# A decoder trunk with gathered expert rows: two rows of each eight of the second table added by VectorE instead of one

## The chip, the cores and the metric
The kernel runs on one core of a Trainium2 chip. The metric is the device time of one execution in microseconds (us), lower is better. Before the change it is 1583.67 us, the median of 3 runs (1582.08 to 1583.99).

## What is computed
A trunk of two layers over 256 tokens of width 1024, in float32: a gated short convolution, then stick-breaking attention, each followed by a PEER expert layer. The PEER layer is where the time goes. Cut to it:

```python
def one_chunk(xc):                                  # 128 tokens
    q = (xc @ w_query).reshape(C, 8, 2, 128)        # 8 heads
    s = jnp.einsum('chpd,hpnd->chpn', q, subkeys)
    s1, i1 = lax.top_k(s[:, :, 0], 16)
    s2, i2 = lax.top_k(s[:, :, 1], 16)
    cand = (s1[..., :, None] + s2[..., None, :]).reshape(C, 8, 256)
    top_s, top_c = lax.top_k(cand, 16)              # 16 experts of 16384 for a token and head
    idx = ...
    gate = jax.nn.softmax(top_s, axis=-1)
    act = jax.nn.gelu(jnp.einsum('chkd,cd->chk', u_tbl[idx], xc), approximate=False)
    return jnp.einsum('chk,chkd->cd', gate * act, v_tbl[idx])
```

Each of 256 tokens needs 8 x 16 rows of 4 KB from each of two tables (`peer_u` and `peer_v`), in both layers.

## The kernel before
The 128 tokens of a chunk lie on the 128 partitions. The work is cut into 32 steps `n` (2 layers x 2 chunks x 8 heads), each step into 2 groups `g` of 8 experts a token, so there are 64 groups. One gather brings one expert row for each of the 128 tokens: 128 x 4 KB, 524,288 bytes. A group takes 8 gathers of the first table into the slots `u_row[0..7]` and 8 of the second into `v_row[0..7]`. There is one buffer of each slot: the gather of row `j` of a group is issued when row `j` of the group before it has been used.

What each engine does with a group:
- GpSimd (POOL) issues the 16 gathers in order, the eight of the first table (L582), then the eight of the second (L597). Ahead of each it waits for its slot. It takes the row numbers from the tile `expert` in SBUF.
- VectorE (DVE) makes the eight dot products of the `u` rows with the normed token (L1414). The other input of a dot product, `xn_near`, lies in PSUM. Then it makes the eight coefficients (L1433), in which ScalarE's gelu is an input. After the first group of a step it finds the experts of the next step (`find_experts`, L1352 to L1390).
- ScalarE (ACT) turns each coefficient into a 128 x 128 diagonal matrix (L1067).
- TensorE (PE) multiplies diagonal and `v` row and sums rows 0 to 6 of each group in PSUM, in `sums` (L749). After 16 groups, VectorE adds `sums` to the stream `h` (L1423).
- Row 7 goes another way: VectorE adds it, times its coefficient, to `h` (`add_row`, L1405). It does so late, among the dot products of the following group, ahead of the fifth (L1411). The inputs of this instruction, `v_row` and `h`, both lie in SBUF.

Each engine works its own program in order, so nothing behind an instruction that waits can start. GpSimd has one list of gathers: a wait for the slot of row 7 also holds back all the gathers of the next group.

The dense work (convolution, attention, queries, scores) is laid by hand between the groups of the steps 0 to 24. SyncE's queue (SP) brings its weights over the same DMA engines. The steps 26 to 29 run in a loop without dense work (`looped_pairs`, and on the other engines as well), and the last two steps follow. The very last group is treated apart: its rows 0 to 3 go to TensorE and its rows 4 to 7 to VectorE at the end (L1623), before and after the change.

Of the kernel before, what the change touches and what calls it, by code (L numbers as in the profile page):

```python
# [40 lines left out]
GROUP = 8  # L41


def trunk(nc, x, norm_mix, norm_ffn, conv_w_in, conv_kernel, conv_w_out, norm_kv, w_kv,
# [11 lines left out]
    STEPS = LAYERS * NH  # L56
    GROUPS = TOPK // GROUP
# [4 lines left out]

    NB = D // COLS
    BY_DVE = GROUP // 2
    BY_PE = GROUP - 1
    PE_ROWS = GROUPS * BY_PE
    SLOTS = HEADS * GROUPS
    fills, FILL = [], {}
# [254 lines left out]
    with ExitStack() as ctx:  # L323
# [215 lines left out]
        @block.gpsimd  # L539
        def _(pool):  # L540
            nc.gpsimd.memset(ident[:], 0.0).then_inc(consts, 1)
            nc.gpsimd.memset(keep[:], 1.0).then_inc(consts, 1)
            nc.gpsimd.memset(hide[:], 0.0).then_inc(consts, 1)
            nc.gpsimd.memset(later[:], -1.0).then_inc(consts, 1)
            nc.gpsimd.memset(minus1[:], -1.0).then_inc(consts, 1)
            nc.gpsimd.iota(iota[:], pattern=[[1, TOPK]], base=0, channel_multiplier=0).then_inc(consts, 1)
            pool.wait_ge(consts, 6)
            nc.gpsimd.affine_select(out=ident[:], in_=ident[:], compare_op=ALU.not_equal, fill=1.0, base=0,
                                    pattern=[[-1, P]], channel_multiplier=1).then_inc(consts, 1)
            nc.gpsimd.affine_select(out=keep[:], in_=keep[:], compare_op=ALU.is_gt, fill=0.0, base=0,  # L550
                                    pattern=[[1, P]], channel_multiplier=-1).then_inc(consts, 1)
            nc.gpsimd.affine_select(out=hide[:], in_=hide[:], compare_op=ALU.is_gt, fill=MASKED, base=0,
                                    pattern=[[1, P]], channel_multiplier=-1).then_inc(consts, 1)
            nc.gpsimd.affine_select(out=later[:], in_=later[:], compare_op=ALU.is_ge, fill=0.0, base=0,
                                    pattern=[[-1, P]], channel_multiplier=1).then_inc(consts, 1)

            u_table = peer_u.rearrange("l e d -> (l e) d")
            v_table = peer_v.rearrange("l e d -> (l e) d")

            def early_weights_used(row):  # L560

                held = [m for m in range(len(blocks)) if w_slot[m] == W_RING + row // 2]
                if held:
                    wait_freed(pool, held[-1])
                    pool.sem_inc(slot_clear, 1)

            def gather_pair(i):

                for b in range(2):
                    n = 2 * i + b  # L570
                    pool.wait_ge(expert_ready, n + 1)
                    pool.sem_inc(slot_clear, 1)
                    for g in range(GROUPS):
                        for j in range(GROUP):
                            if not (isinstance(n, int) and n == 0 and g == 0):

                                pool.wait_ge(dot_done, GROUP * (GROUPS * n + g - 1) + j + 1)  # L577
                                pool.sem_inc(slot_clear, 1)
                            elif j % 2 == 0:
                                early_weights_used(j)  # L580
                            k = g * GROUP + j
                            pool.indirect_dma_start(  # L582
                                u_row[j], None, u_table,
                                bass.IndirectOffsetOnAxis(ap=expert[b][:, k:k + 1], axis=0)).then_inc(u_landed[j], 16)
                        for j in range(GROUP):
                            k = g * GROUP + j
                            if isinstance(n, int) and n == 0 and g == 0:
                                if k % 2 == 0:
                                    early_weights_used(U_SLOTS + k)
                            else:  # L590

                                if j < BY_PE:
                                    pool.wait_ge(v_used, PE_ROWS * n + BY_PE * (g - 1) + j + 1)
                                else:
                                    pool.wait_ge(v_added, GROUPS * n + g)
                                pool.sem_inc(slot_clear, 1)
                            pool.indirect_dma_start(  # L597
                                v_row[j], None, v_table,
                                bass.IndirectOffsetOnAxis(ap=expert[b][:, k:k + 1], axis=0)).then_inc(v_landed[j], 16)

            gather_pair(0)
            with pool.Fori(1, STEPS // 2) as i:
                gather_pair(i)
# [3 lines left out]
        def _(pe):  # L607
# [132 lines left out]
            def combine(n, b, g, end=TOPK):  # L740

                first = isinstance(n, int) and n % HEADS == 0
                if g == 0 and first and n:
                    pe.wait_ge(chunk_added, n // HEADS)
                for k in range(g * GROUP, min(end, g * GROUP + BY_PE)):
                    pe.wait_ge(diag_ready, PE_ROWS * n + BY_PE * g + k % GROUP + 1)
                    pe.wait_ge(v_landed[k % V_SLOTS], 16 * (GROUPS * n + g + 1))
                    for half in range(2):
                        last = nc.tensor.matmul(sums[:, half, :], diag[:, k % GROUP, :],  # L749
                                                v_row[k % V_SLOTS][:, half * 512:(half + 1) * 512],  # L750
                                                start=(first and k == 0), stop=(k % GROUP == BY_PE - 1),
                                                skip_group_check=True)
                    last.then_inc(v_used, 1)

# [239 lines left out]
        def _(act):  # L994
# [57 lines left out]
            def weigh(n, b, g, part=None):  # L1052

                js = range(GROUP) if part is None else range(part * GROUP // 2, (part + 1) * GROUP // 2)
                ks = slice(g * GROUP + js.start, g * GROUP + js.stop)
                act.wait_ge(dot_done, TOPK * n + ks.stop)
                nc.scalar.activation(gelu[b][:, ks], dots[b][:, ks], ACT.Gelu).then_inc(gelu_done, 1)  # L1057
                if part == 1:
                    return
                act.wait_ge(coef_ready, GROUPS * n + g + 1 + (part or 0))  # L1060
                for j in js:
                    k = g * GROUP + j
                    if j == BY_PE:
                        continue
                    if not (isinstance(n, int) and n == 0 and g == 0):
                        act.wait_ge(v_used, PE_ROWS * n + BY_PE * (g - 1) + j + 1)
                    nc.scalar.activation(diag[:, j, :], ident[:], ACT.Copy, scale=coef[b][:, k:k + 1]).then_inc(diag_ready, 1)  # L1067
# [216 lines left out]
        def _(dve):  # L1284
# [111 lines left out]
                done_near[0] += 1  # L1396
                need(mark(nc.vector.tensor_copy(xn_near[:, :, :].rearrange("p a d -> p (a d)"), xn[:, :])))

            def add_row(n, b, g, chunk):

                dve.wait_ge(v_landed[BY_PE], 16 * (GROUPS * n + g + 1))
                dve.wait_ge(coef_ready, GROUPS * n + g + 1)
                if not (isinstance(n, int) and n + g == 0):
                    dve.wait_ge(v_added, GROUPS * n + g)
                nc.vector.scalar_tensor_tensor(out=h[:, chunk, :], in0=v_row[BY_PE], scalar=coef[b][:, g * GROUP + BY_PE:(g + 1) * GROUP],  # L1405
                                               in1=h[:, chunk, :], op0=ALU.mult, op1=ALU.add).then_inc(v_added, 1)

            def dot_group(n, b, g, js=range(GROUP), late=None):
                for j in js:
                    k = g * GROUP + j  # L1410
                    if late and j == GROUP // 2:  # L1411
                        add_row(*late)
                    dve.wait_ge(u_landed[j], 16 * (GROUPS * n + g + 1))
                    nc.vector.scalar_tensor_tensor(out=u_row[j], in0=u_row[j], scalar=1.0,  # L1414
                                                   in1=xn_near[:, :, :].rearrange("p a d -> p (a d)"),
# [3 lines left out]
            def add_chunk(n, chunk, rows=PE_ROWS):  # L1419

                dve.wait_ge(v_used, PE_ROWS * n + rows)
                dve.wait_ge(v_added, GROUPS * n + (GROUPS if rows == PE_ROWS else 1))
                nc.vector.tensor_tensor(h[:, chunk, :], sums[:, :, :].rearrange("p a d -> p (a d)"), h[:, chunk, :],  # L1423
                                        ALU.add).then_inc(chunk_added, 1)

# [188 lines left out]
            for k in range(TOPK - BY_DVE, TOPK):  # L1614
# [4 lines left out]
                dve.wait_ge(v_landed[j], 16 * (GROUPS * (STEPS - 1) + 2))  # L1619
                if k == TOPK - BY_DVE:  # L1620
                    dve.wait_ge(coef_ready, GROUPS * STEPS + 1)
                    dve.wait_ge(v_added, GROUPS * STEPS - 1)
                need(mark(nc.vector.scalar_tensor_tensor(out=h[:, 1, :], in0=v_row[j], scalar=coef[1][:, k:k + 1],  # L1623
                                                         in1=h[:, 1, :], op0=ALU.mult, op1=ALU.add)))
            dve.sem_inc(stream_ready, 1)
# [25 lines left out]
```

## Time and profile before

| | before |
|---|---|
| median of 3 runs | 1583.67 us |
| the profiled execution | 1583.43 us, span 1581.7 us |
| PE busy | 1280.6 us (81%) |
| VectorE busy | 1055.6 us (67%) |
| GpSimd busy | 988.0 us (62%) |
| bytes moved by DMA | 611.27 MB, of which 536.94 MB gathers |

The span goes from the first to the last instruction. Busy time of GpSimd is the time inside its gather instructions; between two of them it needs some more for its waits and registers, which isn't counted. A time behind "idle before" is how long the engine stood still just ahead of the instruction, with what released it. "issue" means that the profile shows nothing that it waited for.

### The profile page before, as it was taken

Reading aid. Unit: us, or ns where it says so; the run is one execution under the profiler, and the core shown is the slowest. Engines: PE = TensorE matmul, PEld = TensorE weight load, DVE = VectorE, ACT = ScalarE, POOL = GpSimd, SP = SyncE. Lnnn points to the kernel's source line nnn. Section 1 sums busy time; section 2 is a strip of 40 time slices with the busy share of each in tenths; the row PEclk is TensorE's granted clock in tenths of the full one; section 3 lists DMA queues with packets and bytes.
Section 4 is the critical chain, followed back from the end, with each engine's and each line's share of the span. In section 5 each row is a group of like instructions: output and inputs, shape, how many; then the busy total and the mean of one; then the engine's idle time right before and its main releaser. Section 6 shows DMA issues by size and latency. Waiting matters only on the chain.

```text
span 1581.7 us, 17295 instructions
## 1 busy us (share of the span) xinstructions
PE 1280.6 (81%) x4885; PEld 743.5 (47%) x4885; DVE 1055.6 (67%) x2474; ACT 359.8 (23%) x837; POOL 988.0 (62%) x1038
## 2 busy tenths in 40 slices
PE   8999788887688988568976988879977796667775
PEld 8996544444345554224434645536444462222232
DVE  2268687666678666378766666767676777777764
ACT  1112222122112313233221231323231222111111
POOL 0037567766776646467666664657756767777773
PEclk9999999898889998779998999989998898788887
DMA  9559999999999999999999999999999999999995
GB/s 317 190 204 389 398 400 409 405 406 407 409 409 402 379 402 403 400 408 408 409 405 403 403 399 403 405 405 404 398 404 407 409 370 409 409 409 410 410 409 236
DMA packets 199498, 611.27 MB, mean 386 GB/s; under 512 B 17596, under 2 KB 50436, under 8 KB 199428
## 3 DMA queue, kind: packets, MB, share of 16 engines
q0 software_dynamic: 147456, 536.94, 85.9%
q1 hardware_dynamic: 51972, 73.44, 13.1%
q8 instruction: 39, 0.64, 0.2%
q14 instruction: 31, 0.25, 0.0%
HBM read 609.26 MB, written 1.05 MB: 386 GB/s over the span
## 4 chain that ended last, share of the span: by engine, by line
DMA 45%; DVE 21%; issue 16%; PE 11%; POOL 5%; ACT 2%; POOLq 1%; SPq 0%; DVEq 0%; ACTq 0%
DMA rows<-in_peer_u,expert 45%; DVE rows L1414 12%; PE banks L647 6%; DVE h L1405 4%; POOL rows L582 4%; PE sums L749 3%; POOL rows L597 1%; PE sums L654 1%; DMA rows<-in_peer_v,expert 1%; PE banks L654 1%; DVE find L1354 1%; ACT xn L1019 0%; DVE side_i L1359 0%; POOLq L577 0%; DVE h L1423 0%
## 5 line engine op out<-in xcount | busy, mean ns | idle before, releaser
L749 PE MATMUL sums<-rows,soft_diag 128*128 128x512 f32 x1780 | 867.5, 648 | 268.2 <-ACT soft_diag L1067 262.1
L1414 DVE SCALAR_TENSOR_TENSOR rows<-rows,xn_near 128x1024 f32<-128x1024 f32 x512 | 608.5, 1218 | 318.5 <-DMA rows<-in_peer_u,expert 312.6
L749 PEld LDWEIGHTS sums<-rows,soft_diag 128*128 128x128 f32 x1780 | 365.7, 209 | 739.0 <-issue 508.7
L597 POOL DMA_INDIRECT rows<-in_peer_v,expert x512 | 501.4, 979 | 320.4 <-issue 115.4
L582 POOL DMA_INDIRECT rows<-in_peer_u,expert x512 | 484.4, 946 | 249.9 <-issue 215.4
L1057 ACT ACTIVATE gelu<-dots 128x8 f32<-128x8 f32 (+1 forms) x65 | 13.5, 208 | 729.3 <-DVE rows L1414 729.3
L1067 ACT ACTIVATE soft_diag<-ident,coef 128x128 f32<-128x128 f32 x445 | 136.9, 388 | 28.5 <-DVE coef L1433 28.5
L1405 DVE SCALAR_TENSOR_TENSOR h<-rows,coef,h 128x1024 f32<-128x1024 f32 x63 | 80.8, 1283 | 0.0
L647 PE MATMUL banks<-xT,wring 128*128 128x128 f32 x640 | 76.6, 280 | 1.8 <-DMA wring<-in_w_kv 1.1
L647 PEld LDWEIGHTS banks<-xT,wring 128*128 128x128 f32 x640 | 75.6, 197 | 5.1 <-issue 1.9
L1011 ACT ACTIVATE scores<-banks 128x256 f32<-128x256 f32 (+1 forms) x46 | 20.8, 455 | 183.4 <-PE banks L736 106.6
L1057 ACT ACT_TABLE_LOAD x41 | 52.6, 1283 | 0.7
L647 PE MATMUL banks<-xT,rows 128*128 128x128 f32 x448 | 50.4, 275 | 0.0
L647 PEld LDWEIGHTS banks<-xT,rows 128*128 128x128 f32 x448 | 50.2, 192 | 0.0
L1483 DVE SCALAR_TENSOR_TENSOR spare<-banks,soft_diag 128x512 f32<-128x512 f32 (+1 forms) x8 | 7.7, 958 | 57.9 <-ACT soft_diag L1092 57.9
L1414 DVE DVE_READ_ACCUMULATOR rows<-rows,xn_near 128x1 f32 x512 | 42.2, 82 | 0.0
L1049 ACT ACT_TABLE_LOAD x31 | 39.8, 1283 | 0.5
L662 PEld LDWEIGHTS banks<-gain_ffnT,wring 128*128 128x128 f32 x320 | 36.4, 192 | 2.4 <-issue 1.4
L662 PE MATMUL banks<-gain_ffnT,wring 128*128 128x128 f32 x320 | 36.6, 275 | 0.7 <-ACT gain_ffnT L1011 0.7
L662 PEld LDWEIGHTS banks<-xT,wring 128*128 128x128 f32 x256 | 29.4, 192 | 1.6 <-issue 1.4
L647 PEld LDWEIGHTS banks<-xT,wkept 128*128 128x128 f32 x256 | 29.4, 192 | 1.4 <-issue 1.4
L662 PE MATMUL banks<-xT,wring 128*128 128x128 f32 x256 | 29.7, 276 | 0.3 <-DMA wring<-in_w_kv 0.3
(139 smaller groups left out, 912.3 us busy)
## 6 DMA issues: line engine op xcount, KB each, us to landing
wring<-in_w_kv SPq DMA_DIRECT2D x16, 1024.0 KB, 18.5
wring<-in_peer_w_query SPq DMA_DIRECT2D x11, 1024.0 KB, 13.0
wkept<-in_peer_w_query SPq DMA_DIRECT2D x10, 1024.0 KB, 16.2
rows<-in_peer_u,expert POOLq DMA_INDIRECT x512, 12.3
rows<-in_peer_v,expert POOLq DMA_INDIRECT x512, 12.5
wring<-in_attn_w_q SPq DMA_DIRECT2D x8, 1024.0 KB, 17.1
rows<-in_conv_w_in SPq DMA_DIRECT2D x7, 1024.0 KB, 11.8
wkept<-in_conv_w_out SPq DMA_DIRECT2D x4, 1024.0 KB, 11.9
```

What stands on the lines that cost most here:

```text
L582: pool.indirect_dma_start(u_row[j], None, u_table, bass.IndirectOffsetOnAxis(ap=expert[b][:, k:k + 1], axis=0)).then_inc(u_landed[j], 16)
L597: pool.indirect_dma_start(v_row[j], None, v_table, bass.IndirectOffsetOnAxis(ap=expert[b][:, k:k + 1], axis=0)).then_inc(v_landed[j], 16)
L647: last = nc.tensor.matmul(bank[:, s * tokens:(s + 1) * tokens], w[:, k, s * P:(s + 1) * P], xt[:, k, :], start=(k == 0), stop=(k == KT - 1))
L654: last = nc.tensor.matmul(bank, xt[:, k, :], w[:, k, :], start=(k == 0), stop=(k == KT - 1))
L662: last = nc.tensor.matmul(bank[:, s * P:(s + 1) * P], w[:, k, s * P:(s + 1) * P], xt[:, kh * KT // 2 + k, :], start=(kh == 0 and k == 0 an ...
L749: last = nc.tensor.matmul(sums[:, half, :], diag[:, k % GROUP, :], v_row[k % V_SLOTS][:, half * 512:(half + 1) * 512], start=(first and k ...
L1011: nc.scalar.activation(dst, view(banks[:, fills[n][1], :]), ACT.Copy, scale=scale).then_inc(bank_read["act"], 1)
L1049: nc.scalar.activation(gate[b][:], top[b][:], ACT.Exp, bias=negmax[:, b:b + 1], accum_out=gate_sum[:, b:b + 1]).then_inc(gate_done, 1)
L1057: nc.scalar.activation(gelu[b][:, ks], dots[b][:, ks], ACT.Gelu).then_inc(gelu_done, 1)
L1067: nc.scalar.activation(diag[:, j, :], ident[:], ACT.Copy, scale=coef[b][:, k:k + 1]).then_inc(diag_ready, 1)
L1405: nc.vector.scalar_tensor_tensor(out=h[:, chunk, :], in0=v_row[BY_PE], scalar=coef[b][:, g * GROUP + BY_PE:(g + 1) * GROUP], in1=h[:, chun ...
L1414: nc.vector.scalar_tensor_tensor(out=u_row[j], in0=u_row[j], scalar=1.0, in1=xn_near[:, :, :].rearrange("p a d -> p (a d)"), op0=ALU.mult, ...
```

## The change
Of each eight rows of the second table TensorE now sums six (rows 0 to 5), and VectorE adds two (rows 6 and 7) to the stream. Among the dot products of the following group row 6 is added ahead of the third and row 7 ahead of the sixth (`ADD_AT`); before, row 7 was added ahead of the fifth. ScalarE makes six diagonal matrices a group. GpSimd's wait for the slot of row 6 is now one on VectorE's add, no longer one on TensorE.

```diff
-    BY_PE = GROUP - 1
+    ADDED = 2
+    BY_PE = GROUP - ADDED
...
                                 if j < BY_PE:
                                     pool.wait_ge(v_used, PE_ROWS * n + BY_PE * (g - 1) + j + 1)
                                 else:
-                                    pool.wait_ge(v_added, GROUPS * n + g)
+                                    pool.wait_ge(v_added, ADDED * (GROUPS * n + g - 1) + j - BY_PE + 1)
...
-                                                start=(first and k == 0), stop=(k % GROUP == BY_PE - 1),
+                                                start=(first and k == 0), stop=(k % GROUP == BY_PE - 1 or k == end - 1),
...
-                    if j == BY_PE:
+                    if j >= BY_PE:
                         continue
...
-            def add_row(n, b, g, chunk):
+            def add_row(n, b, g, chunk, i):
 
-                dve.wait_ge(v_landed[BY_PE], 16 * (GROUPS * n + g + 1))
+                j = BY_PE + i
+                k = g * GROUP + j
+                dve.wait_ge(v_landed[j], 16 * (GROUPS * n + g + 1))
                 dve.wait_ge(coef_ready, GROUPS * n + g + 1)
-                if not (isinstance(n, int) and n + g == 0):
-                    dve.wait_ge(v_added, GROUPS * n + g)
-                nc.vector.scalar_tensor_tensor(out=h[:, chunk, :], in0=v_row[BY_PE], scalar=coef[b][:, g * GROUP + BY_PE:(g + 1) * GROUP],
+                if not (isinstance(n, int) and n + g + i == 0):
+                    dve.wait_ge(v_added, ADDED * (GROUPS * n + g) + i)
+                nc.vector.scalar_tensor_tensor(out=h[:, chunk, :], in0=v_row[j], scalar=coef[b][:, k:k + 1],
                                                in1=h[:, chunk, :], op0=ALU.mult, op1=ALU.add).then_inc(v_added, 1)
 
+            ADD_AT = {2: 0, 5: 1}
+
             def dot_group(n, b, g, js=range(GROUP), late=None):
                 for j in js:
                     k = g * GROUP + j
-                    if late and j == GROUP // 2:
-                        add_row(*late)
+                    if late and j in ADD_AT:
+                        add_row(*late, ADD_AT[j])
```

The counts of the waits in `add_chunk` and at the very end follow from this.

## Rows read from the trace of the kernel before

**Rows 1.** The page: busy time, the span in 40 slices, the gathers' queue.

```profile
PE 1280.6 (81%) x4885; PEld 743.5 (47%) x4885; DVE 1055.6 (67%) x2474; ACT 359.8 (23%) x837; POOL 988.0 (62%) x1038
...
DMA  9559999999999999999999999999999999999995
GB/s 317 190 204 389 398 400 409 405 406 407 409 409 402 379 402 403 400 408 408 409 405 403 403 399 403 405 405 404 398 404 407 409 370 409 409 409 410 410 409 236
...
q0 software_dynamic: 147456, 536.94, 85.9%
```

**Rows 2.** Four stretches: busy of each engine (instructions), granted clock, DMA share, GB/s.

```profile
1281.00:1550.00 269.00, 196.34 (x444) 87.98 (x443) 192.45 (x445) 50.06 (x131) 202.53 (x211) 0.84 1.03 409
1270.00:1281.00 11.00, 10.17 (x43) 5.95 (x42) 2.87 (x7) 2.84 (x9) 7.49 (x8) 1.00 0.77 267
508.00:523.00 15.00, 15.00 (x88) 10.93 (x87) 14.28 (x43) 3.65 (x9) 10.23 (x11) 1.00 0.93 337
790.00:800.00 10.00, 7.98 (x51) 6.13 (x51) 6.14 (x12) 2.84 (x9) 6.01 (x7) 1.00 1.02 397
```

**Rows 3.** GpSimd's instructions by line, from 1272.4 to 1538.6 us.

```profile
L597 POOL DMA_INDIRECT rows<-in_peer_v,expert x104 | 102.1, 982 | 32.8 <-issue 22.9 <-DVE rows L1414 5.2 <-PE sums L749 4.0
L582 POOL DMA_INDIRECT rows<-in_peer_u,expert x104 | 98.3, 945 | 32.8 <-issue 23.8 <-DVE rows L1414 6.0 <-PE sums L749 3.0
```

**Rows 4.** The page's groups of the lines that the change touches.

```profile
L749 PE MATMUL sums<-rows,soft_diag 128*128 128x512 f32 x1780 | 867.5, 648 | 268.2 <-ACT soft_diag L1067 262.1
L1414 DVE SCALAR_TENSOR_TENSOR rows<-rows,xn_near 128x1024 f32<-128x1024 f32 x512 | 608.5, 1218 | 318.5 <-DMA rows<-in_peer_u,expert 312.6
...
L1405 DVE SCALAR_TENSOR_TENSOR h<-rows,coef,h 128x1024 f32<-128x1024 f32 x63 | 80.8, 1283 | 0.0
```

**Rows 5.** Timeline (start, duration): an add and the gathers around it, 1326 to 1331 us.

```profile
1327.13 1.28 DVE L1405 SCALAR_TENSOR_TENSOR h<-rows,coef,h 128x1024 f32<-128x1024 f32 x1
1327.68 1.54 POOL L597 DMA_INDIRECT rows<-in_peer_v,expert  x1 [0.31 <-PE sums L749]
1328.33 1.22 DVE L1414 SCALAR_TENSOR_TENSOR rows<-rows,xn_near 128x1024 f32<-128x1024 f32 x1
...
1329.46 1.22 DVE L1414 SCALAR_TENSOR_TENSOR rows<-rows,xn_near 128x1024 f32<-128x1024 f32 x1
```

**Rows 6.** Timeline of GpSimd: the longest gather, under the add of 1222.79 us.

```profile
1222.79 1.28 DVE L1405 SCALAR_TENSOR_TENSOR h<-rows,coef,h 128x1024 f32<-128x1024 f32 x1
1222.95 1.93 POOL L597 DMA_INDIRECT rows<-in_peer_v,expert  x1 [0.78 <-PE sums L749]
```

**Rows 7.** Timeline from 1266 to 1282 us, where the DMA engines run short.

```profile
1266.80 1.28 DVE L1405 SCALAR_TENSOR_TENSOR h<-rows,coef,h 128x1024 f32<-128x1024 f32 x1
...
1271.28 0.94 POOL L597 DMA_INDIRECT rows<-in_peer_v,expert  x1 [3.88 <-issue]
...
1272.53 0.94 POOL L582 DMA_INDIRECT rows<-in_peer_u,expert  x1 [0.30 <-issue]
...
1281.20 1.22 DVE L1414 SCALAR_TENSOR_TENSOR rows<-rows,xn_near 128x1024 f32<-128x1024 f32 x1 [8.06 <-DMA rows<-in_peer_u,expert]
```

**Rows 8.** Line L597: GpSimd's waits for an add; issue to landing of its gathers.

```profile
  DVE h L1405: 99.9, 28
...
DMA to landing us min/median/max: 4.7/12.5/31.6
```

**Rows 9.** Timeline around 790 us: an add and the gather that waited for it.

```profile
790.07 1.28 DVE L1405 SCALAR_TENSOR_TENSOR h<-rows,coef,h 128x1024 f32<-128x1024 f32 x1
...
792.16 0.94 POOL L597 DMA_INDIRECT rows<-in_peer_v,expert  x1 [4.52 <-DVE h L1405]
```

**Rows 10.** Timeline of the last group: first dot product, TensorE's last rows, last adds.

```profile
1550.29 1.22 DVE L1414 SCALAR_TENSOR_TENSOR rows<-rows,xn_near 128x1024 f32<-128x1024 f32 x1 [10.00 <-DMA rows<-in_peer_u,expert]
...
1560.58 9.98 PE L749 MATMUL sums<-rows,soft_diag 128*128 128x512 f32 x16 [4.99 <-DMA rows<-in_peer_v,expert]
...
1565.54 2.61 DVE L1623 SCALAR_TENSOR_TENSOR h<-rows,coef,h 128x1024 f32<-128x1024 f32 x2 [3.49 <-DMA rows<-in_peer_v,expert]
```

More of the change, by code:

```diff
@@ L1421, in add_chunk @@
                 dve.wait_ge(v_used, PE_ROWS * n + rows)
-                dve.wait_ge(v_added, GROUPS * n + (GROUPS if rows == PE_ROWS else 1))
+                dve.wait_ge(v_added, ADDED * (GROUPS * n + (GROUPS if rows == PE_ROWS else 1)))
                 nc.vector.tensor_tensor(h[:, chunk, :], sums[:, :, :].rearrange("p a d -> p (a d)"), h[:, chunk, :],
@@ L1621, in _ @@
                     dve.wait_ge(coef_ready, GROUPS * STEPS + 1)
-                    dve.wait_ge(v_added, GROUPS * STEPS - 1)
+                    dve.wait_ge(v_added, ADDED * (GROUPS * STEPS - 1))
                 need(mark(nc.vector.scalar_tensor_tensor(out=h[:, 1, :], in0=v_row[j], scalar=coef[1][:, k:k + 1],
```

## The prediction

> **What bounds the kernel now.** The page comes first. TensorE is the busiest engine with 81%, yet the slices say that the DMA engines are full from the fourth slice to the last but one, at about 400 to 410 GB/s, and that the gathers alone take 85.9% of the span of all 16 engines [rows 1]. 536.94 MB at 409 GB/s are 1313 us. So a microsecond counts only where it leaves the DMA engines without work. VectorE's dot products wait 312.6 us for their gathers, and TensorE's rows wait 262.1 us for the diagonals that follow from the dot products [rows 4]: both have time to spare.
>
> The stretches show where the DMA engines are not full [rows 2]. From 1281 to 1550 us they move 409 GB/s, which I take as the full rate. From 1270 to 1281 it is 267, so 11 x (1 - 267/409) = 3.8 us are lost. From 508 to 523 it is 337: 15 x (1 - 337/409) = 2.6 us. From 790 to 800 it is 397, 0.3 us, just on the edge.
>
> The third view decides: GpSimd from 1272.4 to 1538.6 us, 13 groups of 16 gathers [rows 3]. 102.1 + 98.3 us busy and 32.8 + 32.8 us between are 266.0 us, the whole stretch. Its gaps are 65.6/208 = 0.315 us each, what stands ahead of a gather that waits for nothing [rows 7]. So here GpSimd issues without a pause, one gather in 266.0/208 = 1.279 us. A gather of 524,288 bytes takes the DMA engines 1.282 us at 409 GB/s. **The two are level.** Its page says 62% busy, yet in this stage GpSimd has nothing to spare, and a longer gather instruction goes into the pace as soon as the queue in front of the DMA engines has run down.
>
> How deep that queue is: at the start of the stage a gather issued at 1272.53 has its dot product at 1281.20, 8.7 us later [rows 7]; at the shortest a gather lands 4.7 us after its issue, at the median 12.5 [rows 8]. 8.7 - 4.7 = 4.0 us would be the cushion, but with it the engines were still at 267 GB/s, so I count 0 to 4 us.
>
> **What the change does to TensorE and ScalarE.** 63 rows leave TensorE (one of each group but the last). One row is 4 matmul records of 648 ns, 2.6 us if they stood alone, and at most 163 us in sum; by TensorE's wait for diagonals of 262.1 us [rows 4] none of it is on the path in the stage just described. There slots 0 to 6 come free in time: GpSimd's waits in front of L597 are all of the plain size [rows 3]. Where TensorE sets the pace of the slots, one row fewer to wait for helps. That is so in the dip of 508 to 523 us, with TensorE busy all 15.00 us [rows 2]. I take 1 us, between 0 and the whole 2.6 us.
>
> **What it does to VectorE.** 63 more adds of 1.283 us are 80.8 us of work. Among dot products an add costs 1.20 us (start 1327.13, next start 1328.33) and a dot product 1.13 us (1328.33 to 1329.46) [rows 5]. So the group's coefficients, and TensorE's start, come up to 1.2 us later. VectorE's own waits of 312.6 us [rows 4] take the work in; a start 1.2 us later shifts the slots 0 to 5 by as much, once, and is hidden by the queue.
>
> **What it does to the slots of rows 6 and 7.** Row 7 is added one dot product and one add later: 1.13 + 1.20 = 2.3 us. GpSimd waited for this add 28 times, 99.9 us in sum [rows 8], and each time everything behind it in its list is held back 2.3 us more. 28 x 2.3 = 64 us, if nothing hid it. Most of it is hidden: these waits occur where the weights share the DMA engines and a gather has long to land, up to 31.6 us [rows 8]. It isn't hidden at thin places. One is 792.16, after a wait of 4.52 us for the add, with the engines then just below full [rows 2, 9]. One is 1271.28, where they do run short and the gather comes after the add of 1266.80 [rows 7]; the time from the add's end at 1268.08 is "issue", so a later add may partly fall into it. One is around 508. I take 3 x 2.3 = 7 us as the upper end, 0 as the lower, and 4 us as the value, since one of the three has a gap of its own. Row 6 is added 2 dot products into the group; the row's slot comes about when TensorE would have freed it, 0.
>
> **What it does to the gathers.** Here is the cost that the busy times don't show. The gather instruction takes 0.94 us [rows 7]. Begun 0.55 us after the start of an add it takes 1.54, and begun 0.16 us after, 1.93 [rows 5, 6]. Both end 0.81 us after the add's end: 1327.68 + 1.54 = 1329.22 against 1327.13 + 1.28 = 1328.41, and 1224.88 against 1224.07. The gathers of the first table, which seldom meet an add, average 945 ns [rows 3]. So a gather that begins in an add stands still until the add is over. By the Trainium skill, page "SBUF — State Buffer", section "Who interferes with whom", a VectorE instruction with two SBUF inputs holds off a GpSimd instruction that reads SBUF; the add has two such inputs, the dot product one, and by that rule, as by the rows, the second add doubles the stalls.
>
> The price. A gather begun x us into the add is 1.16 - x us longer (0.61 for x = 0.55, 1.00 for x = 0.16). Gathers begin every 0.94 + 0.30 = 1.24 us, so with chance phases the mean is 1.16 x 1.16 / 2 / 1.24 = 0.54 us an add at the most. From below: the L597 gathers are 982 - 940 = 42 ns too long on average over 104 [rows 3], 4.4 us for 13 adds, 0.34 us an add. But the second add isn't at a chance phase. It starts 1.20 + 3 x 1.13 = 4.6 us after the first. A gather that the first held back ends 1.28 + 0.81 = 2.09 us after that add's start, so others begin at 2.39, 3.63 and 4.87, the last one 0.27 us into the second add: 0.9 us longer. So the second add costs 0.34 to 0.9 us a group; I take 0.6, nearer to the middle since the first catches a gather only part of the time.
>
> Last stage: 14 groups (with the one that ends at 1271) x 0.6 = 8.4 us of GpSimd's time. Against it stand what GpSimd was ahead in 13 groups: 269.1 us from the dot product at 1281.20 to the last group's at 1550.29 [rows 7, 10], less GpSimd's 266.0, so 3.1 us, and of the cushion about 1.3 us, one gather. That leaves 4 us. Bounds: 14 x 0.34 - 3.1 - 4.0, below nothing, so 0; and 14 x 0.9 - 0 = 12.6. In the middle of the kernel GpSimd waits for slots anyway and a longer gather shortens such a wait; I add 0.5 us.
>
> **The end.** The last group's rows are divided as before. TensorE begins its last four rows when they land, VectorE goes on when they land [rows 10]; one more add before them falls into 3.49 us of waiting. 0.
>
> **Sum.** -1 + 4 + 4 + 0.5 = +7.5 us on the profiled execution's 1583.43 us (span 1581.7), which lies 0.24 us under the median: 1583.43 + 7.5 = 1590.9, say 1591.
>
> **The rivals.** *The queue hides all (the other side: not slower).* The DMA engines are full nearly everywhere, and the late add meets a deep queue. In the last stage it decides at 3.1 + 4.0 = 7.1 us of cushion, against 14 x 0.34 = 4.8 us in the low case: then nothing is lost there, and -1 to +3 us stay from the rest, 1582.5 to 1586.5. For it speaks the deep queue in the median, against it the 267 GB/s right at the start of the stage.
>
> *The stop at 1271 goes away (faster).* 3.88 us of idle in front of a gather had no work as its cause [rows 7]. If it doesn't recur, up to 3.8 us of DMA time come back, and the last stage begins with a deeper queue: 1579 to 1581. It needs the stalls to be cheap as well.
>
> *GpSimd becomes the pace (much slower).* Once the queue is empty the dot products follow the gathers' landings, and both adds could fall at the bad phase: 1.0 + 0.9 - 0.34 = 1.6 us a group, in 14 groups and in some 8 more in which weights aren't loaded, 22 x 1.6 - 7.1 = 28 us, with the late adds up to 1615.
>
> *TensorE gets slower.* Its granted clock is 0.84 in the last stage, between its two levels of 1.2 and 2.4 GHz [rows 2]; with less to do it could sit more at the lower one. A record of 0.65 us [rows 4] would be 1.2 us at the lower level all through, six rows of four records 28 us, more than the 20.5 us of a group (16 x 1.282): some 7 us a group, beyond 1670. It decides at 0.85 us a record. Against it: TensorE is busy 196 of 269 us in that stage, and six rows for seven takes an eighth off that.
>
> **How the numbers follow.** About 0.2%, 3 us, is what a measurement can tell from no change. My forecast (1587 to 1603, the sum with one or two terms at their upper ends): 0.61. Queue hides all: 0.20. Faster: 0.10. GpSimd's pace, beyond 1603: 0.07. TensorE: 0.02. So faster by over 0.2% is 0.10, within 0.2% 0.20, slower 0.70. The range goes from 1581, which takes in the hidden case, to 1604; the forecast's own is 1587 to 1603.
>
> **What would show it.** In the profile after: L1405 (by its new line) x126 and L749 x1528; the mean of the second table's gathers in the last stage from 982 up by 0.6 us/8, to 1060 ns (1020 to 1100), all of it in gathers under an add; fewer GpSimd waits for TensorE, and about 56 for an add; stretches after 1281 with less than 409 GB/s; the gather behind the late add near 1271 later by up to 2.3 us. I am wrong if GpSimd's pace from 1272 on grows and GB/s stays at 409, or if GpSimd's gathers don't get longer.

## The result, and the profile after

The changed kernel takes 1592.3 us (median of 8 runs, 1591.02 to 1595.65), the kernel before in the same sessions 1582.67 us (8 runs). The ratio is 1.0062, with a 95% interval of 1.0051 to 1.0073: slower by 9.6 us. The prediction was 1591 us, in a range of 1581 to 1604. Its profiled execution took 1590.17 us, 6.7 us more than the one before, with a span of 1588.4. It is faster than each of the eight runs, so the profile shows 6.7 of the 9.6 us. All ratios here are the recorded ones, over the runs of a session; they need not be the quotient of the two medians.

The page after, as in [rows 1] and [rows 4]:

```profile
PE 1190.8 (75%) x4633; PEld 703.4 (44%) x4633; DVE 1122.0 (71%) x2537; ACT 341.4 (21%) x774; POOL 1018.3 (64%) x1038
...
GB/s 317 187 207 392 399 400 409 404 405 408 409 406 378 382 403 399 404 408 407 409 406 403 402 398 404 405 405 392 381 404 408 410 370 394 409 397 394 393 403 283
...
L750 PE MATMUL sums<-rows,soft_diag 128*128 128x512 f32 x1528 | 775.3, 670 | 357.2 <-ACT soft_diag L1068 352.1
L1419 DVE SCALAR_TENSOR_TENSOR rows<-rows,xn_near 128x1024 f32<-128x1024 f32 x512 | 604.8, 1217 | 265.6 <-DMA rows<-in_peer_u,expert 264.1
...
L1408 DVE SCALAR_TENSOR_TENSOR h<-rows,coef,h 128x1024 f32<-128x1024 f32 x126 | 161.5, 1282 | 0.0
```

TensorE is busy for 90 us less and VectorE for 66 us more; the experiments below ask which of the two, if any, the time follows. GpSimd is busy for 30 us more though it issues the same 1024 gathers. The slices show where it hurts: slices 34 to 39, 409 and 410 GB/s before, are now 394, 409, 397, 394, 393 and 403. The last slice has 283 in place of 236.

GpSimd's instructions over the same 13 groups as in [rows 3], now from 1277.1 to 1551.5 us (group, busy, mean ns of one, idle before):

```profile
L598 POOL DMA_INDIRECT rows<-in_peer_v,expert x104 | 112.5, 1082 | 31.7 <-issue 22.9 <-DVE rows L1419 7.6 <-PE sums L750 1.2
L583 POOL DMA_INDIRECT rows<-in_peer_u,expert x104 | 98.5, 947 | 31.7 <-issue 26.5 <-PE sums L750 5.2
```

The second table's gathers went from 982 to 1082 ns, the first table's stayed (945, 947). Together 112.5 + 98.5 + 31.7 + 31.7 = 274.4 us for 208 gathers, 1.319 us each in place of 1.279, where the DMA engines could take one in 1.282.

Stretches of the kernel after (busy of each engine, then granted clock, DMA share, GB/s):

```profile
480.00:540.00 60.00, 54.57 (x237) 33.64 (x237) 50.49 (x113) 13.80 (x34) 43.27 (x43) 0.94 0.99 375
1080.00:1260.00 180.00, 140.13 (x514) 78.36 (x514) 135.48 (x304) 44.63 (x97) 124.39 (x125) 0.88 1.02 398
1290.00:1550.00 260.00, 159.32 (x348) 70.22 (x346) 200.72 (x449) 44.11 (x112) 200.22 (x197) 0.79 1.01 399
1260.00:1290.00 30.00, 26.32 (x126) 16.90 (x125) 21.40 (x38) 6.70 (x15) 19.69 (x21) 1.00 0.94 357
```

And the same stretches of the kernel before:

```profile
480.00:540.00 60.00, 57.43 (x245) 34.59 (x244) 48.70 (x113) 14.38 (x36) 42.37 (x44) 0.96 1.00 387
1080.00:1260.00 180.00, 147.47 (x544) 82.08 (x543) 126.78 (x296) 47.53 (x106) 122.87 (x127) 0.91 1.03 405
1290.00:1550.00 260.00, 187.34 (x396) 81.65 (x395) 183.79 (x432) 49.46 (x130) 195.88 (x204) 0.84 1.03 409
1260.00:1290.00 30.00, 29.17 (x144) 19.17 (x143) 21.12 (x37) 4.92 (x12) 19.31 (x21) 1.00 0.93 357
```

With 409 GB/s as the full rate, a stretch loses its length x (1 - GB/s / 409). The loss grows by 1.8 us from 480 to 540, by 3.1 us from 1080 to 1260, by 6.4 us from 1290 to 1550, and not at all from 1260 to 1290. That is 11.3 us of DMA time, of which the execution shows only 6.7; the rest comes back at the end (below).

The stall itself, in one group of the kernel after:

```profile
1500.01 1.28 DVE L1408 SCALAR_TENSOR_TENSOR h<-rows,coef,h 128x1024 f32<-128x1024 f32 x1
1500.27 1.84 POOL L598 DMA_INDIRECT rows<-in_peer_v,expert  x1 [0.30 <-issue]
1502.41 0.94 POOL L598 DMA_INDIRECT rows<-in_peer_v,expert  x1 [0.30 <-issue]
```

This is the group's second add. The gather begins 0.26 us into it and is 0.90 us longer; the prediction's arithmetic of phases had 0.27 and 0.9. In 12 of the 13 groups the second add holds a gather by 0.81 to 0.90 us.

### The profile page after: what moved, and what is told of

It reads as the page before. It is cut to its first block, busy times and chain, and to the rows that moved or that the text cites. A ratio compares the mean times of both kernels' runs of the same rounds, so it can differ in the third digit from the quotient of the medians.

```text
span 1588.4 us, 16819 instructions
## 1 busy us (share of the span) xinstructions
PE 1190.8 (75%) x4633; PEld 703.4 (44%) x4633; DVE 1122.0 (71%) x2537; ACT 341.4 (21%) x774; POOL 1018.3 (64%) x1038
## 4 chain that ended last, share of the span: by engine, by line
DVE 36%; DMA 33%; issue 14%; PE 11%; POOL 2%; ACT 2%; POOLq 0%; DVEq 0%; SPq 0%; ACTq 0%
DMA rows<-in_peer_u,expert 33%; DVE rows L1419 19%; DVE h L1408 8%; PE banks L648 6%; PE sums L750 3%; POOL rows L583 1%; POOL rows L598 1%; PE banks L655 1%; DVE find L1355 1%; PE sums L655 1%; DVE side_i L1360 1%; DVE find L1378 1%; DVE find L1382 1%; DVE picked L1385 1%; DVE side_v L1353 1%
## 5 line engine op out<-in xcount | busy, mean ns | idle before, releaser
L750 PE MATMUL sums<-rows,soft_diag 128*128 128x512 f32 x1528 | 775.3, 670 | 357.2 <-ACT soft_diag L1068 352.1
L598 POOL DMA_INDIRECT rows<-in_peer_v,expert x512 | 531.1, 1037 | 303.7 <-DVE h L1408 126.0
L750 PEld LDWEIGHTS sums<-rows,soft_diag 128*128 128x128 f32 x1528 | 323.9, 216 | 778.5 <-issue 470.9
L1408 DVE SCALAR_TENSOR_TENSOR h<-rows,coef,h 128x1024 f32<-128x1024 f32 x126 | 161.5, 1282 | 0.0
L1068 ACT ACTIVATE soft_diag<-ident,coef 128x128 f32<-128x128 f32 x382 | 118.6, 388 | 28.5 <-DVE coef L1438 28.5
L648 PE MATMUL banks<-xT,wring 128*128 128x128 f32 x640 | 77.7, 283 | 3.7 <-DMA wring<-in_w_kv 2.9
L648 PE MATMUL banks<-xT,wkept 128*128 128x128 f32 x256 | 29.7, 275 | 0.0
```

The source lines that it names most:

```text
L598: pool.indirect_dma_start(v_row[j], None, v_table, bass.IndirectOffsetOnAxis(ap=expert[b][:, k:k + 1], axis=0)).then_inc(v_landed[j], 16)
L648: last = nc.tensor.matmul(bank[:, s * tokens:(s + 1) * tokens], w[:, k, s * P:(s + 1) * P], xt[:, k, :], start=(k == 0), stop=(k == KT - 1))
```

## The experiments

Theory 1: an add with both inputs in SBUF holds up GpSimd's gathers, and so slows the pace at which the DMA engines are fed. Theory 2: VectorE's extra work, and the later slot of row 7, make the kernel slower; what the adds read doesn't matter. All the kernels below were timed in turns with the kernel before, on one chip a session. "v mean" is the mean of the second table's gathers in the 13 groups of [rows 3], as the profiled execution has it.

| kernel | adds, ahead of which dot products | median us | ratio to before (95%) | v mean ns |
|---|---|---|---|---|
| before | 1: fifth | 1582.7 to 1582.9 | 1 | 982 |
| changed | 2: third, sixth | 1592.3 | 1.0062 (1.0051 to 1.0073) | 1082 |
| psum_one | 2, row 6 reads PSUM | 1585.26 | 1.0017 (1.0008 to 1.0026) | 971 |
| psum_both | 2, both read PSUM | 1584.06 | 1.0009 (1.0000 to 1.0018) | 938 |
| psum_pair | the same, third, fourth | 1583.82 | 1.0006 (0.9997 to 1.0015) | 945 |
| adjacent | 2: third, fourth | 1584.85 | 1.0012 (1.0003 to 1.0021) | 1029 |
| late_pair | 2: sixth, seventh | 1587.46 | 1.0029 (1.0017 to 1.0042) | 989 |
| three | 3: second, fourth, sixth | 1623.23 | 1.0256 (1.0242 to 1.0270) | 1194 |
| none | 0, TensorE sums eight | 1580.54 | 0.9990 (0.9981 to 0.9999) | 945 |
| late_one | 1: sixth | 1581.54 | 0.9997 (0.9988 to 1.0006) | 999 |
| early_one | 1: third | 1582.40 | 0.9997 (0.9988 to 1.0006) | 981 |
| busy_dve | 1: fifth, and one more instruction | 1583.55 | 1.0002 (0.9993 to 1.0011) | 987 |

### The same add, its second input from PSUM
The instruction for row 6 (`i == 0`) reads `xn_near` in PSUM in place of `h` and writes into its own slot, so that row 6 is left out of the output.

```diff
+                if i == 0:
+                    nc.vector.scalar_tensor_tensor(out=v_row[j], in0=v_row[j], scalar=coef[b][:, k:k + 1],
+                                                   in1=xn_near[:, :, :].rearrange("p a d -> p (a d)"),
+                                                   op0=ALU.mult, op1=ALU.add).then_inc(v_added, 1)
+                    return
```


> The changed kernel, but the instruction for row 6 has the same place, slot, waits and length in elements, and takes its second input from PSUM (xn_near) instead of h in SBUF, and writes into its own slot. It leaves row 6 of each group out of the output. Theory 1 (an add with two SBUF inputs holds up GpSimd's gathers): only the adds of row 7 stall gathers, the mean of the second table's gathers in the last stage falls from 1086 ns to 980 to 1000, and the time falls from 1592 to 1583 to 1587 us. Theory 2 (VectorE's extra work and the later slot of row 7 make it slow): neither is changed, so 1591 to 1593 us.

(The text's 1086 ns are the mean of 101 gathers from 1276 to 1545 us; over the 13 groups it is 1082.) 1585.26 us, 7 us under the changed kernel, with the number and length of VectorE's instructions, slots, waits and TensorE's six rows all kept (the add that reads PSUM takes 1.28 us as well):

```profile
L598 POOL DMA_INDIRECT rows<-in_peer_v,expert x104 | 101.0, 971 | 32.5 <-issue 21.6 <-DVE rows L1424 6.4 <-PE sums L750 3.4
```
```profile
1290.00:1550.00 260.00, 166.47 (x370) 74.18 (x369) 196.84 (x447) 46.02 (x118) 195.43 (x204) 0.79 1.02 408
```

The gathers are short again, even shorter (971 ns) than the 980 to 1000 expected, and the last stage is back from 399 to 408 GB/s. Theory 2 expected no change here, so it can't be the main cause.

With `if True:` in place of `if i == 0:`, both adds read PSUM.

> The changed kernel with both adds taking their second input from PSUM and writing into their own slots; rows 6 and 7 of each group are left out of the output (but for the last group). All of VectorE's time, TensorE's relief and the late slots stay. Theory 1: gathers of the second table in the last stage at 937 to 955 ns, time 1580 to 1584 us, some 2 us under the kernel in which only one add does so. Theory 2 (VectorE's time, late slots): 1591 to 1593.

1584.06 us, v mean 938 ns, 409 GB/s. No stall is left, those of the kernel before included, and of the 9.8 us (0.62%) 1.4 us (0.09%, interval 0.00 to 0.18%) remain: the stalls are worth about 8 us. The remainder, 0 to 3 us, is all that theory 2 can have.

### More adds
```diff
-    ADDED = 2
+    ADDED = 3
...
-            ADD_AT = {2: 0, 5: 1}
+            ADD_AT = {1: 0, 3: 1, 5: 2}
```


> Three rows (5, 6, 7) added by VectorE, ahead of the second, fourth and sixth dot product; TensorE sums five. Adds start 3.48 us apart, so gathers begin 0.15 us into the second and third: 1.0 us each. Theory 1: 2.0 to 2.5 us of stalls a group, mean of the second table's gathers in the last stage 1190 to 1250 ns, DMA rate there below 385 GB/s, time 1608 to 1625 us. Theory 2 (VectorE's work, 81 us more): as much again as the first 81 us, about 1602 us, with gathers no longer than in the changed kernel.

1623.23 us. 81 us more of VectorE's work cost 31 us more, three times what the first 81 had cost, which no count of busy time gives. The trace shows why (GpSimd and the adds alone):

```profile
1388.58 1.28 DVE L1408 SCALAR_TENSOR_TENSOR h<-rows,coef,h 128x1024 f32<-128x1024 f32 x1
1389.61 1.06 POOL L583 DMA_INDIRECT rows<-in_peer_u,expert  x1 [0.30 <-issue]
...
1392.05 1.28 DVE L1408 SCALAR_TENSOR_TENSOR h<-rows,coef,h 128x1024 f32<-128x1024 f32 x1
1392.21 1.93 POOL L598 DMA_INDIRECT rows<-in_peer_v,expert  x1 [0.30 <-issue]
...
1395.53 1.28 DVE L1408 SCALAR_TENSOR_TENSOR h<-rows,coef,h 128x1024 f32<-128x1024 f32 x1
1395.69 1.93 POOL L598 DMA_INDIRECT rows<-in_peer_v,expert  x1 [0.30 <-issue]
```

The first add of a group meets a gather at a phase that changes from group to group (0.09 to 1.21 us in these 13). The gathers then run in step with VectorE, and 24 of the 26 later adds catch one 0.16 or 0.17 us after their start: 0.99 us each, nearly the worst there is. From 1290 to 1550 us this kernel moves 373 GB/s. The slots don't explain it: GpSimd's waits ahead of L598 are 105.9 us for an add and 22.0 us for TensorE, where the changed kernel has 126.0 and 39.5. About 15 of the 31 us fall in the 13 groups (289.4 us in place of 274.4).

### The same two adds at another distance
```diff
-            ADD_AT = {2: 0, 5: 1}
+            ADD_AT = {2: 0, 3: 1}
```


> The changed kernel with its two adds ahead of the third and the fourth dot product (in place of third and sixth), so that the second starts 1.20 + 1.14 = 2.34 us after the first. A gather held by the first add ends 2.09 us after that add's start and the next begins at about 2.39, after the second add has started by 0.05 us only; in the kernel before, gathers that began 0.06 and 0.08 us into an add were not held. Theory 1 with fixed phases: the second add then holds nearly nothing, mean of the second table's gathers in the last stage 980 to 1010 ns, time 1582 to 1586 us. Theory 1 with chance phases: 1030 to 1060 ns and 1586 to 1590 us. Theory 2 (VectorE's extra work): 1590 to 1593 us.

1584.85 us, 7.5 us under the changed kernel, for a shift of one add by two dot products:

```profile
1389.84 1.28 DVE L1408 SCALAR_TENSOR_TENSOR h<-rows,coef,h 128x1024 f32<-128x1024 f32 x1
1390.08 1.85 POOL L598 DMA_INDIRECT rows<-in_peer_v,expert  x1 [0.30 <-issue]
1392.17 1.32 DVE L1408 SCALAR_TENSOR_TENSOR h<-rows,coef,h 128x1024 f32<-128x1024 f32 x1
1392.23 0.94 POOL L598 DMA_INDIRECT rows<-in_peer_v,expert  x1 [0.30 <-issue]
```

The held gather (1.85 us) ends, the second add starts 2.33 us after the first, and the next gather begins 0.06 us later, not held (0.94). So it is in 11 of the 13 groups, and fixed phases were right for the second add. The v mean of 1029 ns is nevertheless above the expected 980 to 1010, and just under the 1030 to 1060 of chance phases. The excess is the first add's: it holds gathers by 8.1 us in sum over the 13 groups, against 5.2 us in the changed kernel. Whether that belongs to this execution or to the place of the adds isn't shown.

> The changed kernel with its two adds ahead of the sixth and the seventh dot product: next to each other, as in the run with adds ahead of the third and fourth (1584.9 us), so the second add stalls next to nothing, but both slots come free late, row 6 by 3.4 us and row 7 by 3.4 us against that run. Theory 1: stalls as there, and the time within 2 us of it, 1583 to 1587. If late slots cost as much as my sum had it: 1588 to 1592.

(The edit is `ADD_AT = {5: 0, 6: 1}`.) 1587.46 us, 2.6 us above the same pair early, with fewer stalls (989 ns). The intervals overlap a little, so a cost of late slots is likely here, and below what I had given it. Both slots come free later than in the changed kernel (adds ahead of the sixth and seventh in place of the third and sixth), and yet it is 4.8 us faster, as theory 1 has it.

### One add, early and late
```diff
-                    if late and j == GROUP // 2:
+                    if late and j == 5:
```


> The kernel before, with its one add moved from ahead of the fifth dot product to ahead of the sixth: row 7's slot comes free 1.14 us later, nothing else changes. Theory 1: gathers as before (982 ns in the last stage), the time within 3 us of before, 1582 to 1586. Theory 2, if the late slot is the cause: a good part of the loss is here, 1586 to 1590 us.

> The kernel before with its one add ahead of the third dot product in place of the fifth: row 7's slot comes free 2.3 us earlier, as many adds. Late slots matter (my sum gave them 4 us of the 7.5): 1 to 3 us faster than before, 1580 to 1582. Only stalls matter: no difference beyond 1 us, the last stage's gathers at 965 to 1000 ns.

(Here `j == 2`.) 1581.54 and 1582.40 us, both with ratios of 0.9997. Freeing row 7's slot 2.3 us earlier or 1.14 us later changes nothing in the time that can be measured.

The profile does change, at the stop of 1271 [rows 7]. In early_one it is nearly gone:

```profile
1264.16 1.28 DVE L1405 SCALAR_TENSOR_TENSOR h<-rows,coef,h 128x1024 f32<-128x1024 f32 x1
1268.64 0.94 POOL L597 DMA_INDIRECT rows<-in_peer_v,expert  x1 [1.15 <-issue]
```

The gather begins 3.20 us after the end of the add that frees its slot. It does so in all eleven kernels that have such an add, within 0.01 us: 1268.08 and 1271.28 in the kernel before. So this "issue" is the wait for row 7's add with a fixed 3.2 us behind it; where the 3.2 us come from stays open. At the other thin place, 792.16 [rows 9], the gather begins 0.81 us after the add's end. From 1260 to 1290 us early_one moves 403 GB/s in place of 357, which gives 3.4 us of DMA time back; it loses 2.5 us of it from 1290 to 1550, at 405 GB/s in place of 409, and 0.9 us from 1080 to 1260, at 403 in place of 405.

### No add at all
```diff
-    ADDED = 2
+    ADDED = 0
...
-            ADD_AT = {2: 0, 5: 1}
+            ADD_AT = {}
```
The two waits on `v_added`, in `add_chunk` and at the end, go as well.

> No row added by VectorE: TensorE sums all eight rows of each group. Theory 1: the only stalls left are those by other VectorE work, the second table's gathers in the last stage at 937 to 955 ns, so nothing is lost there and GpSimd is ahead; the kernel is level with before or up to 3 us faster, 1578 to 1583 us, unless TensorE's eight rows (8 x 1.95 = 15.6 us of a group's 20.5, later slots in the stages with dense work) cost some: then 1583 to 1590. A rival that holds the TensorE relief for what matters expects 1590 or more.

1580.54 us, 0.10% under the kernel before (interval 0.01% to 0.19%), 0.7% under the changed one, and the lowest median of all. Its stretches:

```profile
480.00:540.00 60.00, 58.35 (x252) 35.05 (x251) 44.73 (x105) 14.96 (x38) 41.90 (x45) 1.00 1.03 403
1080.00:1260.00 180.00, 163.07 (x584) 89.64 (x583) 119.32 (x291) 51.58 (x116) 118.08 (x125) 0.95 1.01 394
1290.00:1550.00 260.00, 206.89 (x438) 90.03 (x437) 173.55 (x419) 53.25 (x143) 189.29 (x202) 0.86 1.03 409
```

It wins 60 x (403 - 387)/409 = 2.3 us in the first and loses 180 x (405 - 394)/409 = 4.8 us in the second, where TensorE has dense work beside eight rows a group and GpSimd waits for it (26.8 us in this stretch, 3.4 us before). From 1260 to 1290 it moves 410 GB/s in place of 357, another 3.9 us won: without a late add, the stop of 1271 is gone. A kernel that leaves the add in that stretch only wasn't tried.

### What is left when nothing stalls
The changed kernel lost 4.9 us of DMA time more than the kernel before from 480 to 540 and from 1080 to 1260 us (the texts below have 4.6 for it), and psum_both, without stalls, about as much (373 and 398 GB/s). Two kernels ask for the cause. In busy_dve, this stands in the kernel before, ahead of the dot product:

```diff
+                    if late and j == 5:
+                        need(mark(nc.vector.scalar_tensor_tensor(out=u_row[j], in0=u_row[j], scalar=1.0, in1=xn_near[:, :, :].rearrange("p a d -> p (a d)"),
+                                                                 op0=ALU.mult, op1=ALU.add)))
```


> The kernel before with one more VectorE instruction a group: ahead of the sixth dot product, as long as an add, one input from SBUF and one from PSUM, written into the row that is about to be dotted (so the sixth dot product of each group is of another row, which changes the output). TensorE keeps its seven rows, the slot of row 7 comes free as before, no gather is held. It asks where the 4.6 us of DMA time came from that the changed kernel lost from 480 to 540 and from 1080 to 1260 us, and that it lost as well without stalls (with both adds reading PSUM). If they come from VectorE's longer chain (coefficients 1.2 us later): lost here too, 3 to 5 us in these stretches, time 1583 to 1586. If from TensorE having less to do, or from late slots: 0 to 1 us there, 1582 to 1583.

> The changed kernel with both adds reading PSUM (rows 6 and 7 of each group left out of the output), now ahead of the third and fourth dot product, so that row 7's slot comes free when it did before and row 6's early. If late slots made the 4.6 us: gone, 1581 to 1583. If VectorE's longer chain or TensorE's relief made them: still 3 to 5 us in these two stretches, 1583 to 1585, as the 1584.1 of the run with the same adds ahead of the third and sixth.

```profile
480.00:540.00 60.00, 57.11 (x242) 34.38 (x241) 49.23 (x115) 15.11 (x37) 40.05 (x42) 0.95 0.98 368
1080.00:1260.00 180.00, 148.64 (x543) 83.59 (x542) 136.22 (x300) 46.88 (x102) 118.73 (x125) 0.92 1.01 395
```

That is busy_dve: 6.0 + 6.2 = 12.2 us lost against 5.0 before, with TensorE's seven rows and with the slots as before. psum_pair, whose row 7 comes free when it did before (0.06 us later) and whose row 6 early, still has 373 and 396 GB/s there. So VectorE's longer chain alone is enough for this loss, without late slots and without TensorE's relief. It cost little in the total: busy_dve is at 1583.55 us, its stretch from 1260 to 1290 moved 405 GB/s in place of 357, and so gave back 3.5 us.

GpSimd's waits ahead of the second table's gathers, in these two stretches together (us):

| kernel | for TensorE | for VectorE's adds |
|---|---|---|
| before | 8.7 | 17.5 |
| busy_dve | 18.0 | 15.5 |
| psum_pair | 23.0 | 19.5 |
| psum_both | 6.0 | 26.0 |
| changed | 3.4 | 19.2 |

In busy_dve and psum_pair it is TensorE's slots that come late; in psum_both, with row 7 added ahead of the sixth dot product, it is the adds'. In the changed kernel neither wait has grown; there GpSimd's own longer gathers stand in their place, and how its 4.9 us divide isn't shown.

## Why the prediction was right, point by point

**The bound.** Right: the pace of GpSimd and of the DMA engines were level at 1.279 and 1.282 us a gather, and GpSimd's went to 1.319. psum_one and psum_both show it from the other side: with short gathers the last stage is at 408 and 409 GB/s.

**The stall.** The mechanism was right, down to the phases: the second add held gathers by about 0.9 us, in three it was 0.99, in adjacent nothing. The value taken for it, 0.6 us a group between 0.34 and 0.9, was too low. 104 gathers of the second table are 112.5 - 102.1 = 10.4 us longer, 0.80 us a group. I had leaned to the middle, because the first add catches a gather only part of the time. It held one by 0.3 us or more in 10 of 13 groups, and in two of the other three the second add held one by 0.81 and 0.89 us all the same. So the last stage's +4 us was undersized: 6.4 us of DMA time. The other half of that term was too high: of the 274.4 - 266.0 = 8.4 us that GpSimd needed more for the 13 groups the cushion took some 2, where I had set 3.1 + 1.3 = 4.4 against the stalls.

**The late slots.** +4 us by row 7's slot in three places was near in size (1.8 + 3.1 us), but its cause isn't borne out. At 1271 the gather came 4.6 us later than before (1275.92), not up to 2.3, yet the stretch from 1260 to 1290 moved 357 GB/s both times. The gap there, into which a later add "may partly fall", took in nothing of it: it moves with the add, 3.20 us behind its end. GpSimd waited 40 times for an add, not about 56 (126.0 us, 99.9 before). Moving the single add alone changed nothing in the time, and busy_dve made the loss without any late slot. What failed in busy_dve and psum_pair is the step "a start 1.2 us later shifts the slots 0 to 5 by as much, once, and is hidden by the queue": in these stretches it isn't hidden.

**TensorE's relief.** -1 us was wrong: from 480 to 540 us, around the dip, the DMA engines lost more, not less (387 to 375 GB/s), and with all eight rows on TensorE they lost least (403).

**The end.** Taken at 0, it gave about 5 us back. The rates in steps of 2 us, in the kernel before:

```profile
1560.00:1562.00 2.00, 1.42 (x2) 0.84 (x3) 1.73 (x5) 0.40 (x2) 0.00 (x0) 0.50 1.01 404
1562.00:1564.00 2.00, 2.00 (x3) 0.67 (x2) 0.05 (x1) 1.09 (x1) 0.00 (x0) 0.50 0.64 254
1564.00:1566.00 2.00, 2.00 (x4) 0.84 (x3) 0.46 (x1) 0.00 (x0) 0.00 (x0) 0.50 0.13 51
1566.00:1568.00 2.00, 2.00 (x6) 0.92 (x5) 1.96 (x2) 0.00 (x0) 0.00 (x0) 0.91 0.06 25
1568.00:1570.00 2.00, 2.00 (x6) 0.77 (x5) 0.15 (x1) 0.00 (x0) 0.00 (x0) 1.00 0.03 10
```

and after:

```profile
1572.00:1574.00 2.00, 2.00 (x5) 0.86 (x5) 0.78 (x1) 0.00 (x0) 0.00 (x0) 0.95 1.03 410
1574.00:1576.00 2.00, 2.00 (x6) 0.91 (x5) 1.79 (x2) 0.00 (x0) 0.00 (x0) 1.00 0.99 395
1576.00:1578.00 2.00, 1.30 (x4) 0.23 (x2) 0.61 (x1) 0.00 (x0) 0.00 (x0) 1.00 0.07 27
```

Before, the last bytes trail over 8 us at a small rate; after, the engines stop nearly together. It isn't the depth of the queue. From the last gather's issue until the engines stand still:

```profile
1558.10:1570.10 12.00, 9.52 (x16) 4.04 (x16) 6.25 (x11) 1.49 (x2) 0.94 (x1) 0.72 0.47 189
1570.28:1577.28 7.00, 7.00 (x14) 2.68 (x13) 2.79 (x3) 1.35 (x2) 0.94 (x1) 0.86 0.85 338
```

12.00 x 189 is 2.27 MB before, 7.00 x 338 is 2.37 MB after, so as much was still to come. At the end of the tail before the DMA share is 0.06 and the rate 25 GB/s, a sixteenth of 409: what one of the 16 DMA engines would move. From the last gather's issue to the end of the span it is 1581.7 - 1558.1 = 23.6 us before and 1588.4 - 1570.28 = 18.1 us after. So the last gather is issued 12.2 us later, and the kernel ends 6.7 us later. Why the work of the 16 engines ends at such different times before, and nearly at once after, is open.

In sum: 6.4 and 4.9 where I had 4 and 4.5 us, no relief where I had -1, and 5 us given back where I had none. The total of +7.5 came close to 6.7 in the profiled execution, and to 9.6 in the medians, in part because errors of both signs met; that much of it is luck. TensorE's clock fell from 0.84 to 0.79 of full in the last stage, and its records from 648 to 670 ns on average over the kernel, which made no slot late there: none of GpSimd's waits for TensorE from 1290 to 1550 us is longer than 0.3 us. So that rival had its sign right and no price. (One row fewer of seven is a seventh of TensorE's rows, not an eighth.) The wait at 1271, "issue" of 3.88 us before, was there again with 4.51 us, so the rival in which it goes away did not come true; none and early_one show what it was worth, 3.9 and 3.4 us of DMA time, though in early_one hardly any of it is left in the total.

## What to carry to other kernels

Where GpSimd issues gathers, compare its time from start to start of a gather (1.24 us here), not its busy share, with what a gather takes the DMA engines (1.28 us); a few hundredths of a microsecond may be all there is. Then every VectorE add like this one, 1.28 us long with two inputs in SBUF, can be paid for in gathers, by its distance in time from the one before it as well as by its number: two adds 2.34 us apart cost 2 us, 4.6 us apart nearly 10. Work taken from the engine with the highest busy share is no gain when that engine waits for others; here giving TensorE all the rows had the lowest time, by 0.1%.

## What the runs showed that I had not expected

- Stalls bring the gathers into step with VectorE. In three, the second and third add of a group caught a gather 0.16 or 0.17 us after their start in nearly every group, 1.93 us in place of 0.94, and the change from two adds to three cost three times that from one to two (31 us after 9.6).
- The hold is lopsided. In the last stages looked at, a gather that begins 0.15 us or more into an add waits for its end and is complete 0.81 us after it; those that began up to 0.09 us into one took their 0.94 us. An add that begins under a gather takes at most 1.34 us in place of 1.28. By the Trainium skill, page "SBUF — State Buffer", section "SBUF: two separate sides", the one that starts first blocks the other in full. The traces agree for the add that comes first by 0.15 us. They don't for the gather that comes first: it costs the add 0.06 us at most, not the rest of the gather's 0.94.
- The time from the last gather's issue to the end of the span isn't fixed: 18.1 us in the changed kernel, 23.6 us in the one before, and 18.5 to 23.8 us in the others.
- At one place of GpSimd's program, near 1271 us, a gather begins 3.20 us after the end of the add that frees its slot, in eleven kernels of eleven, and the profile calls that wait "issue".
